# Key scores of a routed expert layer: kept in SBUF instead of DRAM, with masks built on chip and eight rows spread by products

### Which function is being tuned?

```python
def peer_ffn(hn, wq, subkeys, u, v):
    ...
    def chunk(xc):
        q = (xc @ wq).reshape(PEER_CHUNK, PEER_HEADS, 2, PEER_DKEY // 2)
        s = jnp.einsum('chpd,hpkd->chpk', q, subkeys).astype(jnp.float32)
        s1, i1 = lax.top_k(s[:, :, 0], PEER_TOPK)
        s2, i2 = lax.top_k(s[:, :, 1], PEER_TOPK)
        cand = (s1[..., :, None] + s2[..., None, :]).reshape(PEER_CHUNK, PEER_HEADS, PEER_TOPK * PEER_TOPK)
        ...
        top, sel = lax.top_k(cand, PEER_TOPK)
        expert = jnp.take_along_axis(cidx, sel, axis=-1)
        g = jax.nn.softmax(top, axis=-1)
        act = jax.nn.gelu(jnp.einsum('cd,chkd->chk', xc, u[expert]).astype(jnp.float32))
        return jnp.einsum('chk,chkd->cd', (g * act).astype(v.dtype), v[expert])

def trunk_layer(...):
    ...
    h = h + mixer_output(o_ret, rg, gn_g, o_cmp, o_slc, o_win, gates, w_out).astype(h.dtype)
    h = h + mem_attend(rms_norm(h, g_mem), mk, mv, w_mq, w_mo).astype(h.dtype)
    h = h + peer_ffn(rms_norm(h, g_ffn), p_wq, p_keys, p_u, p_v).astype(h.dtype)
```

### What does the change do?

Each tile's key scores are copied from PSUM to a place of their own in SBUF, and routing reads them there; only the sample's are still stored to DRAM and loaded once, to turn 8 tokens x 8 heads into 64 partitions. The two masks that were multiplied with the queries are no longer loaded: the tile is set to zero and the queries are copied onto its diagonal blocks. The sample's eight normed rows are no longer stored and loaded spread: sixteen products, each with a one-hot matrix that picks one of the eight rows (a broadcast view of the identity), write one half row to all 128 partitions of a PSUM bank, and ScalarE copies it to `hn_s`. Some waits move with the places: the memory-key stores are waited for ahead of the loop, and the page-key gathers wait for key queries instead of score stores.

```diff
+HNS_AT = SAMPLE_ROWS + 18
...
-        sc_hn = scratch("sc_hn", (DB, D))
-        sc_scores = scratch("sc_scores", (NT, P, H, 2 * NKEY))
+        sc_scores = scratch("sc_scores", (DB, H, 2 * NKEY))
...
+        key_scores = {(0, four): base.part(r2 + (3 + four) * D, D) for four in range(2)}
+        key_scores |= {(1, 0): base.part(r2 + 3 * D, D), (1, 1): base.part(NT * D_IN + SAMPLE * D, D)}
...
+        row_of = ident[:, 0:DB].unsqueeze(2).broadcast_to((P, DB, P))
...
-            sp.dma_start(own_q[0:64, :, :], c["own_q"]).then_inc(own_in, 16)
...
-            sp.dma_start(own_m, c["own_m"]).then_inc(own_in, 16)
...
-            sp.wait_ge(hn_ready, 3 * NT + 2)
-            sp.dma_start(sc_hn, hn3[0:DB, SAMPLE, :]).then_inc(scratch_stored, 16)
-            sp.wait_ge(scratch_stored, 64)
-            sp.wait_ge(scores_stored, 16 * NT)
-            sp.dma_start(hn_s.rearrange("p b d -> p (b d)"), sc_hn.rearrange("b d -> (b d)").partition_broadcast(P)).then_inc(hns_in, 16)
...
                     if p == PAGES_AT and y == 0:
-                        pool.wait_ge(scores_stored, 16 * 3)
+                        pool.wait_ge(qp_done, 2 * H)
...
+                for i in range(2 * DB):
+                    yield HNS_AT + i
+                    b, half = divmod(i, 2)
+                    pe.matmul(claim(half)[:, :], row_of[0:DB, b, :], tail.hn[SAMPLE][0:DB, half * 512:(half + 1) * 512],
+                              start=True, stop=True).then_inc(hns_done, 1)
+                    freed[half] = (hns_ready, i + 1)
...
-                    if t == 0 and four == 0:
-                        act.activation(s_head[:, 0:2, x, :], src[:, 0:2], ACT.Copy)
-                    act.activation(s_stage[t][0:R, 4 * four:4 * four + 4, x, :], src, ACT.Copy).then_inc(ps_ready, 1)
-                if four:
-                    act.wait_ge(ps_ready, 4 * (t + 1))
-                    act.dma_start(sc_scores[t, 0:R], s_stage[t][0:R].rearrange("p i x n -> p i (x n)")).then_inc(scores_stored, 16)
+                    if x == 0 and (t, four) == (1, 0):
+                        act.wait_ge(routed, ROUTED[0, 3])
+                    act.activation(key_scores[t, four][0:R, :, x, :], src, ACT.Copy).then_inc(ps_ready, 1)
+                if t == SAMPLE and four:
+                    act.wait_ge(ps_ready, 4 * NT)
+                    act.dma_start(sc_scores.rearrange("b (y i) n -> b (y i n)", y=2),
+                                  arena[0:DB, x0 + AREA2:x0 + AREA2 + 2 * D]).then_inc(scores_stored, 16)
...
-            def load_scores(upto):
-
-                while loaded[0] <= min(upto, len(ROUTE_ORDER) - 1):
...
-                    act.dma_start(s_head[0:src.shape[0], i % 3].rearrange("p x n -> p (x n)"), src
-                                  ).then_inc(s_head_in[i % 3], 16)
...
+                yield SAMPLE_ROWS + 6 + H + 3
+                act.wait_ge(scores_stored, 16)
+                act.dma_start(s_head[0:64].rearrange("p x n -> p (x n)"), sc_scores.rearrange("b h n -> (b h) n")
+                              ).then_inc(s_head_in, 16)
+                for i in range(2 * DB):
+                    yield HNS_AT + 1 + i
+                    b, half = divmod(i, 2)
+                    act.wait_ge(hns_done, i + 1)
+                    act.activation(hn_s[:, b, half * 512:(half + 1) * 512], banks[half][:, :], ACT.Copy).then_inc(hns_ready, 1)
...
-            load_scores(2)
+            act.wait_ge(y_stored, 16 * 6)
             rows_transposed(mid, mid.tiles)
...
-                dve.wait_ge(own_in, 32)
+                order(dve.memset(qm_mask, 0.0))
                 dve.wait_ge(qm_ready, 3 * HM)
-                tt(qm_mask.rearrange("p c (h b) -> p c h b", h=HM), own_m.rearrange("p c (h b) -> p c h b", h=HM),
-                   back.qT_m[:, :, P:P + DB].unsqueeze(1).broadcast_to((P, 32, HM, DB)), ALU.mult
-                   ).then_inc(qmask_ready, 1)
+                dve.tensor_copy(qm_diagonal, back.qT_m[:, :, P:P + DB]).then_inc(qmask_ready, 1)
...
-                nth = ROUTED[t, head] - 1
-                if nth < 2:
-                    dve.wait_ge(ps_ready, 2)
+                if t < PT:
+                    dve.wait_ge(ps_ready, 4 * t + 2 * (head // 4) + 2)
+                    scores = key_scores[t, head // 4][:, head % 4]
                 else:
-                    dve.wait_ge(s_head_in[nth % 3], 16 * (nth // 3 + (nth % 3 == 2)))
+                    dve.wait_ge(s_head_in, 16)
+                    scores = s_head
                 yield
-                yield from best16(top_v, top_i, s_head[:, nth % 3])
+                yield from best16(top_v, top_i, scores)
...
                 if (n, x) == (HEADS, 0):
-                    dve.wait_ge(hns_in, 32)
+                    dve.wait_ge(hns_in, 16)
+                    dve.wait_ge(hns_ready, 2 * DB)
```

More of the change, by code:

```diff
@@ L98 @@
 ROUTED_BEFORE = [1 + sum(map(len, routing_steps()[:n])) for n in range(HEADS)]
-SCORES_FROM = {ROUTED[1, 0] - 1: 47, ROUTED[3, 0] - 1: 175, ROUTED[SAMPLE, 0] - 1: 223}
 SAMPLE_AT = 46
@@ L285, in trunk_kernel @@
         coef_m = ar.take(DB, DB)
-        s_head = ar.take(3, 2, NKEY)
+        s_head = ar.take(2, NKEY)
         cand = ar.take(256)
@@ L309, in trunk_kernel @@
         hn_cur = hn3[:, 0, :]
-        s_stage = [base.part(r2 + 3 * D, 2 * D).take(H, 2, NKEY)]
-        s_stage += [base.part(W_BANK + H * 256 * (t % 3), H * 256).take(H, 2, NKEY) for t in range(1, NT)]
+        key_scores = {(0, four): base.part(r2 + (3 + four) * D, D) for four in range(2)}
+        key_scores |= {(1, 0): base.part(r2 + 3 * D, D), (1, 1): base.part(NT * D_IN + SAMPLE * D, D)}
+        key_scores |= {(2, 0): base.part(XW - D, D), (2, 1): base.part(NT * D_IN + 2 * D, D)}
+        key_scores |= {(3, four): base.part(NT * D_IN + (3 + four) * D, D) for four in range(2)}
+        key_scores |= {(SAMPLE, four): base.part(AREA2 + four * D, D) for four in range(2)}
+        key_scores = {which: part.take(4, 2, NKEY) for which, part in key_scores.items()}
         hn_s = base.part(W_BANK, DB * D).take(DB, D)
+        row_of = ident[:, 0:DB].unsqueeze(2).broadcast_to((P, DB, P))
         ar = base.part(W_BANK, BG * 512)
@@ L325, in trunk_kernel @@
         q_mask = ar.take(BG, 64)
-        own_q = ar.take(BG, 64)
+        q_diagonal = base.part(AREA2, BG * 68).take(BG, 68)[:, :, 0:R4]
         keyT = ar.take(2, 512)
@@ L423, in trunk_kernel @@
         ar = base.part(AREA1, AREA1W)
-        mid.hnT = ar.take(KC, mid.width)
+        mid.qT_p = Arena(arena, ar.at, ar.end).take(H, mid.width)
+        mid.hnT = base.part(XW - KC * mid.width, KC * mid.width).take(KC, mid.width)
         mid.catT = {t: mid.hnT[:, :, mid.at[t]:mid.at[t] + P] for t in mid.tiles}
-        mid.qT_p = Arena(arena, ar.at, ar.end).take(H, mid.width)
         mid.qT_m = ar.take(HM, mid.width)
@@ L444, in trunk_kernel @@
         qm_mask = ar.take(32, 32)
-        own_m = ar.take(32, 32)
+        qm_diagonal = base.part(AREA2, 32 * 33).take(HM, DB, 33)[:, :, :, 0]
         mkT_s = ar.take(2, 512)
@@ L565, in trunk_kernel @@
         scores_stored = sem("scores_stored")
-        s_head_in = [sem(f"s_head_in{k}") for k in range(3)]
+        s_head_in = sem("s_head_in")
         dots_done = sem("dots_done")
@@ L573, in trunk_kernel @@
         hns_in = sem("hns_in")
+        hns_done = sem("hns_done")
+        hns_ready = sem("hns_ready")
         row_in = [sem(f"row_in{k}") for k in range(RING)]
@@ L586, in trunk_kernel @@
         fin_gain_in = sem("fin_gain_in")
-        own_in = sem("own_in")
         s_cat_ready = sem("s_cat_ready")
@@ L807, in _ @@
             load_half(back.home[1], wq[:, :, halves[1]])
-            for piece, (s, v) in enumerate(((qp_done, 2 * H + 4), (scores_stored, 16 * PT), (m_keyT_done, DB),
+            for piece, (s, v) in enumerate(((qp_done, 2 * H + 4), (qp_done, 3 * H), (m_keyT_done, DB),
                                             (m_keyT_done, 2 * DB))):
@@ L832, in _ @@
                         sp.dma_start(dst.rearrange("b (h k) -> (b h) k", h=H), src).then_inc(scratch_stored, 16)
-                    sp.wait_ge(scratch_stored, 96)
+                    sp.wait_ge(scratch_stored, 80)
                     sp.dma_start(expert_s[:, :], sc_expert.rearrange("b s -> s b"), allow_slow_non_contiguous=True).then_inc(idx_ready, 16)
@@ L842, in _ @@
             sp.wait_ge(s_stored, 16)
-            sp.wait_ge(scratch_stored, 96)
+            sp.wait_ge(scratch_stored, 80)
             sp.wait_ge(y_stored, 16 * (2 + 4 + NT))
-            sp.wait_ge(scores_stored, 16 * NT)
+            sp.wait_ge(scores_stored, 16)
         @block.gpsimd
@@ L1761, in pair_gelu @@
                                ).then_inc(gelu_tanh, 1)
-            def load_scores(upto):
-                while loaded[0] <= min(upto, len(ROUTE_ORDER) - 1):
[L1766 to L1771, removed]
-                    act.dma_start(s_head[0:src.shape[0], i % 3].rearrange("p x n -> p (x n)"), src
```

(15 more changed lines are left out.)

### What did one profiled run look like?

One profiled execution on the slowest core, in us unless ns is written; L12 is line 12 of the kernel. 1 busy time (PEld: TensorE's weight loads), 2 busy tenths in 40 slices (PEclk: granted clock), 3 DMA queues, 4 the chain that ended last, 5 costly groups with the idle time before them and its releaser, 6 DMA issues. The chain is left out here.

```text
span 2074.2 us, 32621 instructions
## 1 busy us (share of the span) xinstructions
PE 1347.3 (65%) x12511; PEld 611.7 (29%) x12511; DVE 1296.9 (63%) x4085; ACT 407.3 (20%) x1248; POOL 650.6 (31%) x560
## 2 busy tenths in 40 slices
PE   7999888887865784367556533755555657663352
PEld 3444755545432252022122200222231224330000
DVE  3311147711777876686766788777766676758766
ACT  3011254622122211022102101022121100210001
POOL 0000000000334444746433334334343334433442
PEclk9999789999975786567555555876787755555565
DMA  8222440065899999999999999999999989999996
GB/s 248 81 81 83 123 153 1 14 213 183 319 415 415 402 415 402 406 365 413 416 407 407 371 394 339 403 408 414 414 413 414 408 353 413 413 392 416 411 407 254
DMA packets 137745, 674.15 MB, mean 325 GB/s; under 512 B 25440, under 2 KB 36736, under 8 KB 69648
## 3 DMA queue, kind: packets, MB, share of 16 engines
q0 software_dynamic: 78016, 562.07, 66.8%
q1 hardware_dynamic: 54584, 101.75, 14.1%
q10 hardware_dynamic: 4992, 8.26, 1.1%
HBM read 661.66 MB, written 14.56 MB: 326 GB/s over the span
## 5 line engine op out<-in xcount | busy, mean ns | idle before, releaser
L886 POOL DMA_INDIRECT arena<-in_peer_uv,expert x512 | 602.8, 1177 | 1127.3 <-PE row_sum L1545 750.4
L2555 DVE CUSTOM_DVE_ANT_0 arena<-arena 128x1024 f32<-128x1024 f32 x520 | 638.2, 1227 | 396.2 <-DMA arena<-in_peer_uv,expert 387.7
L1545 PE MATMUL row_sum<-arena 32*32 32x512 f32 x8192 | 453.3, 925 | 634.0 <-DVE arena L2591 604.5
L1545 PEld LDWEIGHTS row_sum<-arena 32*32 32x32 f32 x8192 | 70.8, 127 | 846.8 <-DVE arena L2591 805.9
L1757 ACT ACTIVATE arena<-arena 128x2 f32<-128x2 f32 x260 | 53.2, 205 | 1131.6 <-DVE arena L2555 1122.3
L940 PE MATMUL bank<-arena 128*128 128x512 f32 (+2 forms) x288 | 100.5, 576 | 0.0
L940 PE MATMUL row_sum<-arena 128*128 128x512 f32 (+3 forms) x272 | 96.8, 559 | 0.0
L1217 PE MATMUL bank<-arena 128*128 128x128 f32 (+2 forms) x448 | 88.5, 351 | 1.7 <-ACT arena L1738 1.0
L1217 PEld LDWEIGHTS bank<-arena 128*128 128x128 f32 x448 | 79.0, 246 | 34.2 <-issue 24.5
L1152 PE MATMUL bank<-arena 128*128 128x512 f32 (+1 forms) x160 | 77.1, 631 | 0.9 <-issue 0.9
L1760 ACT ACTIVATE arena<-arena 128x2 f32<-128x2 f32 x260 | 53.3, 205 | 106.6 <-DVE arena L2561 106.4
(11 more groups left out here) (318 smaller groups left out, 1923.8 us busy)
## 6 DMA issues: line engine op xcount, KB each, us to landing
arena<-in_peer_wq SPq DMA_DIRECT2D x8, 2048.0 KB, 28.8
arena<-in_w_in SPq DMA_DIRECT2D x6, 2048.0 KB, 7.8
arena<-in_w_mo SPq DMA_DIRECT2D x4, 2048.0 KB, 20.1
arena<-in_w_out SPq DMA_DIRECT2D x4, 2048.0 KB, 19.0
arena<-in_peer_uv,expert POOLq DMA_INDIRECT x512, 10.5
arena<-in_w_mq SPq DMA_DIRECT2D x3, 2048.0 KB, 29.4
arena<-in_w_out SPq DMA_DIRECT2D x8, 512.0 KB, 13.8
sc_scores<-arena ACTq DMA_DIRECT2D x4, 1024.0 KB
```

What stands on the lines that cost most here:

```text
L886: pool.indirect_dma_start(out=ring[k], out_offset=None, in_=a["peer_uv"], in_offset=bass.IndirectOffsetOnAxis(ap=idx, axis=0)).then_inc(ro ...
L1545: ins = pe.matmul(row_sum[y][o * QUARTER:(o + 1) * QUARTER, cols], spread[tokens, p % SPREADS, y, :], ring[k][tokens, D + half * 512:D + ( ...
L2555: return dve.tensor_tensor_reduce(out=ring[k][:, 0:D], in0=ring[k][:, 0:D], in1=other, scale=1.0, scalar=0.0, op0=ALU.mult, op1=ALU.add, a ...
```

### How fast was the old version?

| | |
|---|---|
| median of 3 runs | 2085.05 us (2078.01 to 2087.41) |
| the profiled execution, its own time | 2076.04 us |
| its span in the profile | 2074.2 us |
| busy: TensorE, VectorE, ScalarE, GpSimd | 1347.3, 1296.9, 407.3, 650.6 us |
| moved by DMA | 674.15 MB, of which 562.07 MB by GpSimd's queue (gathers) |
| granted TensorE clock, mean | 0.715 of full speed |

### What happened to the run time?

New time over old: 0.984, so faster.

The changed kernel takes 2048.09 us (median of 4 runs, 2043.92 to 2049.58), the kernel before 2081.53 us (4 runs, 2076.94 to 2087.41). The ratio is 0.984, with a 95% interval of 0.9818 to 0.9862: 33.4 us less. The profiled execution has a span of 2046.3 us, and the DMA engines moved 661.02 MB in it against 674.15 MB, 13.1 MB less.

A forecast was written before the change was run, and what follows sets the result against it. The prediction took the kernel to be bound by expert gathers on full DMA engines from about 560 us: 32 us for 13.3 MB, less 3 us for the first store and a few for VectorE, gave 28 off 2085, 2057 us (range 2040 to 2076).

The forecast's parts named there:

- What bounds the loop: Expert loop from about 560 us on: 16 full DMA engines set the pace; 13.3 MB fewer bytes beside the gathers save 32 us.
- the score traffic: In the expert loop: score stores (4 x 1.0 MB) and loads (30 x 0.128 MB, about 3.9 MB) that the change takes away.
- The rate: Two stretches of the expert loop at 414 and 409 GB/s: each byte beside the gathers costs time at about 0.41 MB per us.
- The eight rows: Spread load of the sample's rows, 4.2 MB, taken away; at 1854.76 us the chain waits 24.34 us for a gather there.
- The masks: Two mask loads of 0.5 and 0.25 MB, taken away and counted among the bytes saved at 0.41 MB per us.
- The added work: Sixteen products on TensorE, one per pair of gathers, and sixteen ScalarE copies: off the path, with room in about 5 us per pair.
- The way to end slower: In-order TensorE: sixteen steps each delay the next pair by 3.51 us, 56 us more, about 2113 us; chance of slower 0.05.
- the first tile's store: Score store of about 1 MB, probably ahead of the saturated gather stream, so 3 us were subtracted from the saving.
- VectorE's stretches: Short stretches of the loop where VectorE sets the pace: a few us more subtracted from the saving.

### Why was the prediction right, and which term was off?

**What bounds the loop.** The prediction said that full DMA engines set the pace of the expert loop, so that every transfer beside the gathers costs its bytes at about 0.41 MB per us. This is the main cause of the gain, and it was shown. With the score stores and loads put back as 8.1 MB of traffic that the computation does not wait for, the kernel took 2064.2 us instead of 2048.1; with all their waits put back but 8 KB in each, 2049.3 us. The bytes cost 16.1 us, the waits 1.2 us; counted from the first gather to the end, 19.5 and 1.3 us. In two stretches of the loop the changed kernel's DMA engines are still busy all the time at 408 and 411 GB/s; it moves 13.1 MB less and takes 33.4 us less, 0.39 MB per us. The parts add up: the score traffic's 19.5 us, the waits' 1.3, the 9.6 of the eight rows' load (below) and 2 for the masks by their bytes make 32.4 us, and the loop became 32.1 us shorter. The pace is not set by the DMA engines everywhere: from 1220 to 1280 us of the kernel before, VectorE is busy for 55.45 of 60 us and they move 330 GB/s. The Trainium skill, page "DMA: Bandwidth & Descriptors", section "Issuing engines are not separate DMA queues", says that transfers started by any engine run on the same 16 DMA engines and interleave; the trace agrees: traffic issued by ScalarE alone lengthened the dot products' wait for GpSimd's gathers from 362.8 to 380.9 us.

**The rate.** The 0.41 MB per us were taken from two stretches of the loop, 414 and 409 GB/s, and they held. The Trainium skill, page "HBM Reference", section "Specifications (TRN2)", says that a core streaming alone goes well above its share of about 358 GB/s and is bounded by its 16 DMA engines; the 408 to 417 GB/s of the stretches with full DMA engines agree with that.

**The eight rows.** The load of the sample's eight rows, spread over 128 partitions, was put at 4.2 MB, about 10 us. With it put back in place of the sixteen products that replace it the kernel took 2058.6 us, 10.5 us more (9.6 from the first gather on). The prediction pointed to a wait of 24.34 us for a gather as the place of this load, which is true, but some 4 us of that wait belong to three output stores that stood in the queue behind the load and only moved.

**The masks.** The two mask loads that are gone, 0.8 MB or 2 us by their bytes, were not put back by themselves, so their price is not shown.

**The added work.** The prediction said that one of these products per pair of gathers fits on TensorE beside the row products of 1.94 us. It does: 2.07 us for a product and 2.02 for the row products, as the changed kernel shows them, lie under the 5.1 us that a pair of gathers takes, and the products are not on the chain of waits. The way to end slower (each product holding up the next pair) did not occur with one; with every product and copy made twice, TensorE needed 5.65 us per pair, was busy for 40.00 of 40 us, and the kernel took 2055.1 us. So the room was real but less than one more product of this size.

**The term that was off.** Bytes over rate gave 32 us; 3 us were taken off for the first tile's store, which was thought to fall ahead of the saturated stream, and about 1 more for stretches in which VectorE sets the pace, which left 28 us. (The transfers named add up to 13.1 MB, not to the 13.3 written there; 32 us stands.) The runs gave 33.4 us, with an interval of 28.7 to 37.9, and the loop in the two profiles became 32.1 us shorter. The predicted time was 9 us too long: 5.4 us of it by this saving, and 3.5 because the kernel before took 2081.5 us in four runs, not the 2085 from which the sum began.

The term that was mis-sized is the first store, put at nothing. The kernel before, on the timeline (start us, us, engine and line, what; idle time before it and what ended it in brackets) from the first gather: the store's issue, ScalarE's wait for it, and TensorE up to the row products of the first pair:

```profile
526.80 0.94 POOL L886 DMA_INDIRECT arena<-in_peer_uv,expert  x1 [277.24 <-DVE expert L2498]
526.86 0.35 ACTq L1741 DMA_DIRECT2D sc_scores<-arena  x1
531.90 1.09 ACT L1695 ACTIVATE arena<-bank 128x512 f32<-128x512 f32 x2 [5.08 <-DMA sc_scores<-arena]
532.56 1.97 PE L1139 MATMUL bank<-arena 128*128 128x128 f32 x8 [5.80 <-ACT arena L1695]
534.32 11.32 PE L1152 MATMUL bank<-arena 128*128 128x512 f32 x24
545.57 1.14 PE L1545 MATMUL row_sum<-arena 32*32 32x512 f32 x32
```

The changed kernel, from its first gather at 531.05 us:

```profile
531.89 1.15 PE L1136 MATMUL bank<-arena 128*128 128x128 f32 x8 [0.60 <-ACT arena L1698]
532.88 10.48 PE L1149 MATMUL bank<-arena 128*128 128x512 f32 x24
545.21 1.16 PE L1548 MATMUL row_sum<-arena 32*32 32x512 f32 x32 [1.85 <-DVE arena L2580]
```

The store was issued 0.06 us after the first gather. ScalarE waited 5.1 us for it, TensorE then waited 5.8 us for ScalarE's copies, and the row products of the first pair stood behind that background work: they began 18.8 us after the first gather, against 14.2 in the changed kernel. By the issue of the gathers, the first eight pairs took 5.9 us more in the kernel before (44.3 us against 38.4, to the first gather of the ninth), and the difference is 6.0 us after 32 of the 260 pairs. So at the start of the loop a wait set the time, which the prediction named (ScalarE waits "no longer for the first score store") but gave no price. With the traffic alone put back the first eight pairs took 40.5 us; with the waits and 8 KB in each, where ScalarE waited 1.8 us, 40.9. No run has the wait for a store of full size by itself, so how the 5.9 us split between the wait and the bytes is not shown. The 1 us for VectorE's stretches is too small to be told from the scatter.

### What carries over to other kernels?

Where the DMA engines are full for most of a loop, cost every transfer in it by its bytes at the rate that the stretch shows, whoever issues it and whether or not anything waits for it, and take nothing off for a transfer that seems to lie at the edge before its issue time is compared with the first gather's and it is known who waits for it. Work that replaces a load is free only up to the slack of its engine in one turn of the loop: add its time to what the engine does per turn and compare with the turn's DMA time. A long wait in the chain beside a large load may also hold transfers that were queued behind it, so don't read the load's price from that wait alone.

### What was not expected of the hardware?

TensorE's slack in the loop ends about where its work per pair passes the 5.1 us of a pair's gathers: 4.1 us of work per pair left the DMA rate at 417 GB/s in the stretch from 1860 to 1900 us, and 5.65 us lowered it to 363. The kernel before lies between them: from 1797 to 1837 us a background step of 3.51 us joins the row products of 1.94 us, 5.45 us per pair, TensorE is busy for 39.84 of 40 us, and the rate is 392. All three are at a granted clock of 0.50, the lower level of 1.2 GHz. And putting back all the waits of the score traffic, for four stores and some thirty loads, cost 1.2 us in all: apart from one wait of 1.8 us on ScalarE for the first store, no compute engine is seen waiting for one of these transfers of 8 KB.
